# A decoder layer on eight cores: other places for the cache copies, and one bank for the last two down slices

## What was changed

Four things. The 14 copies of the first norm's loop and the one at gate slice 6 are gone from there. The first three residual rows and the norm's parameters are issued right after `("sy", 3)`, rows first. Ten copies more are issued in the attention units (`PT` 7 to 13, `PV` 7 to 9), and 46 are spread over `u` and `d` of the channel mix from its first `d` on, one for each 7.3 us of PE's work as the list reckons it. Down slices 6 and 7 of a tile are summed in one PSUM bank, and DVE adds once.

```diff
+        MIX_COPIES, COPY_US = 46, 7.3
...
-                FM += [("d", 6, tt), ("d", 7, tt)]
+                FM.append(("d", 7, tt))
...
+        for at, x in enumerate(FM):
+            if at < FM.index(("d", 0, 0)) or x[0] not in ("u", "d"):
+                continue
+            if spent >= paid and spent < MIX_COPIES * COPY_US:
+                FMC.add(x)
+                paid += COPY_US
+            spent += 0.45 if x[0] == "u" and x[3] == 4 else 1.73
...
-                        for fi in range(4):
-                            m = pe.matmul(ps[B.bank(key)][:, :], hid[G % 2][bi][:, fi, tt % 4 * 128:tt % 4 * 128 + 128], wdn_t[G % 2][:, fi, hf * 512:(hf + 1) * 512], start=(fi == 0), stop=(fi == 3))
+                        for sl in slices:
+                            for fi in range(4):
+                                m = pe.matmul(ps[B.bank(key)][:, :], hid[sl % 2][bi][:, fi, tt % 4 * 128:tt % 4 * 128 + 128], wdn_t[sl % 2][:, fi, hf * 512:(hf + 1) * 512],
+                                              start=(fi == 0 and sl == slices[0]), stop=(fi == 3 and sl == slices[-1]))
...
-                            dve.wait_ge(S["acc"], DNN["d", G - 1, tt, hf])
+                            dve.wait_ge(S["acc"], DNN["d", 5 if G == 7 else G - 1, tt, hf])
...
-                    if x[2] == 2 and x[1] % 2 == 0:
+                    if x[2] == 2 and x[1] % 2 == 0 and x[1] < 6:
                         copy_at(B.end(("g3", x[1], x[2])))
+                elif x == ("sy", 3):
+                    sp.wait_ge(S["yae"], 16)
+                    sp.wait_ge(S["yc"], 4 * NB)
...
+                    for k in range(3):
+                        sp_xf(k)
+                    for j in range(2):
+                        sp.dma_start(out=lnt[:, j, :], in_=lnp[j].partition_broadcast(128)).then_inc(S["d_lnt"], 16)
...
-                if x[0] == "S" and 1 <= x[1] < 16 or x[0] == "PT" and (x[1] < 7 or x[1] >= 16 and x[1] % 2) or x[0] == "PV" and (x[1] < 7 or x[1] in (18, 22)):
+                if x[0] == "S" and 1 <= x[1] < 16 or x[0] == "PT" and (x[1] < 14 or x[1] >= 16 and x[1] % 2) or x[0] == "PV" and (x[1] < 10 or x[1] in (18, 22)):
...
             for k in range(3, NT):
                 sp.wait_ge(S["wod"], 2 * (k - 3) + 2)
                 sp_xf(k)
-                if True:
-                    copy_at(B.end(("wo", k - 3, 0)))
...
             for x in FM:
-                if x[0] == "u" and x[1] > 0:
-                    if x[1] < 6 and UPN[x] * 3 % 7 < 3:
-                        copy_at(B.end(x) - 1)
-            while left:
-                copy_at(B.end(("u", 7, 0, 0)))
+                if x in FMC:
+                    copy_at(B.end(x if x[0] == "u" else x + (0,)) - 1)
+            assert not left
```

More of the change, by code:

```diff
@@ L508, in build_program @@
                     B.add(x + (hf,), B.ring(8), "acc", len(DNN))
+        FMC = set()
+        spent, paid = 0.0, 0.0
+        for at, x in enumerate(FM):
[5 more added lines that the diff above has]
+            spent += 0.45 if x[0] == "u" and x[3] == 4 else 1.73
         HID = {}
@@ L864, in pe_out @@
                     bi = min(tt // 4, 4)
[L865 to L869, removed]
+                    slices = (6, 7) if G == 7 else (G,)
+                    for sl in slices:
+                        if ("d", sl) not in seen:
+                            seen.add(("d", sl))
+                            pe.wait_ge(S["d_wdn%d" % (sl % 2)], 16 * (sl // 2 + 1))
+                        for name, done in HID[sl, bi].items():
+                            pe.wait_ge(S[name], done)
                     for hf in range(2):
@@ L1642, in sp_program @@
                 elif x[0] == "g":
-                    if x[2] == 2 and x[1] % 2 == 0:
+                    if x[2] == 2 and x[1] % 2 == 0 and x[1] < 6:
                         copy_at(B.end(("g3", x[1], x[2])))
+                elif x == ("sy", 3):
+                    sp.wait_ge(S["yae"], 16)
+                    sp.wait_ge(S["yc"], 4 * NB)
+                    sp.wait_ge(S["d_cstp"], 16)
+                    sp.wait_ge(S["d_csts"], 16)
+                    for k in range(3):
+                        sp_xf(k)
+                    for j in range(2):
+                        sp.dma_start(out=lnt[:, j, :], in_=lnp[j].partition_broadcast(128)).then_inc(S["d_lnt"], 16)
                 if x == ("PV", 7):
@@ L1655, in sp_program @@
                     copy_at(B.end(x))
[L1656 to L1663, removed]
             for k in range(3, NT):
```

## What the kernel has to compute

```python
z = x @ w_in                                   # conv parts, q/k/v of three head groups, gates
...
ya = merge of three dilated attentions         # the sample group's reads its caches
m  = sig(gc) * (yc @ w_conv_out) + sig(ga) * (ya @ w_attn_out)
x1 = layer_norm(ALPHA * x + m @ w_o)           # the first norm
x2 = layer_norm(ALPHA * x1 + relu(x1 @ w_up)**2 @ w_down)   # the channel mix, d_ff = 4096
new_kv = kv_all[:, -min(window, w + t_len):]   # the cache, shifted by 8 rows: a copy from HBM to HBM
```

## The kernel as it stood

| what | value |
|---|---|
| time, median of 3 | 1325.83 us |
| span of the profiled execution, slowest core | 1320.3 us |
| spans of the eight cores | 1303.4 to 1320.3 us |
| PE / DVE / ACT / POOL busy | 1124.2 / 712.6 / 446.4 / 265.7 us |
| q1 (SyncE's queue) / q0 (GpSimd's queue), share of 16 DMA engines | 39.9% / 36.4% |
| L1398, DVE add of a down slice, x238 | 162.5 us, mean 691 ns |
| copies of 1 MB, `kv2048s<-c` x64 | median 33.1 us from issue to landing |
| residual rows, `arena<-xm` x17 | median 20.9 us from issue to landing |
| 890 to 1000 us (channel mix) | PE busy 110.00 us, clock 1.00, DMA 0.97 |

### Profiler output for the unedited kernel

One profiled execution on the slowest core, in us unless ns is written; L12 is line 12 of the kernel. 1 busy time (PEld: TensorE's weight loads), 2 busy tenths in 40 slices (PEclk: granted clock), 3 DMA queues, 4 the chain that ended last, 5 costly groups with the idle time before them and its releaser, 6 DMA issues.

```text
span 1320.3 us, 22347 instructions; the slowest of 8 cores (1303.4 to 1320.3 us)
## 1 busy us (share of the span) xinstructions
PE 1124.2 (85%) x7192; PEld 567.6 (43%) x7192; DVE 712.6 (54%) x1256; ACT 446.4 (34%) x908; POOL 265.7 (20%) x236
## 2 busy tenths in 40 slices
PE   4679985598578768899999677799999999999993
PEld 1347644346234334344444333344444444444441
DVE  1433473375466576354445656563554637366897
ACT  0023443245423333242332445704223140414442
POOL 4434320241142234000000322300000000000434
PEclk9889998699789789899999889999999999999997
DMA  9997639964885868978858999339999999994122
GB/s 156 182 175 165 130 108 156 176 182 133 158 159 118 156 130 167 159 132 148 157 105 181 194 199 255 85 63 161 194 159 160 171 171 171 164 163 133 72 81 111
DMA packets 58131, 199.48 MB, mean 151 GB/s; under 512 B 6210, under 2 KB 18754, under 8 KB 52004
## 3 DMA queue, kind: packets, MB, share of 16 engines
q1 hardware_dynamic: 41252, 127.24, 39.9%
q0 software_dynamic: 16768, 70.82, 36.4%
HBM read 249.12 MB, written 106.89 MB: 270 GB/s over the span
## 4 chain that ended last, share of the span: by engine, by line
PE 63%; DMA 18%; DVE 8%; ACT 5%; issue 4%; POOL 2%; DVEq 0%; ACTq 0%; SPq 0%; POOLq 0%
PE ps L874 17%; PE ps L596 17%; PE ps L860 17%; DMA arena<-xm 8%; DMA arena<-xmt 4%; PE ps L630 3%; DMA v512p<-arena 2%; PE ps L747 2%; PE ps L654 2%; DMA arena<-tabm 2%; ACT arena L961 2%; DMA arena<-wao 1%; DVE arena L1195 1%; PE ps L648 1%; PE ps L669 1%
## 5 line engine op out<-in xcount | busy, mean ns | idle before, releaser
L596 PE MATMUL ps<-arena 128*128 128x512 bf16 (+2 forms) x1760 | 350.4, 355 | 76.4 <-DMA arena<-xmt 30.4
L596 PEld LDWEIGHTS ps<-arena 128*128 128x128 bf16 x1760 | 156.2, 101 | 256.2 <-issue 119.3
L860 PE MATMUL ps<-arena 128*128 128x512 bf16 (+1 forms) x1280 | 245.1, 351 | 0.8 <-ACT arena L1079 0.6
L874 PE MATMUL ps<-arena 128*128 128x512 bf16 x1088 | 240.3, 381 | 3.8 <-DVE arena L1386 2.9
L1398 DVE TENSOR_TENSOR arena<-ps,arena 128x512 f32<-128x512 f32 x238 | 162.5, 691 | 36.5 <-DVE arena L1398 32.0
L860 PEld LDWEIGHTS ps<-arena 128*128 128x128 bf16 x1280 | 115.6, 99 | 124.0 <-issue 5.7
L1089 ACT ACTIVATE arena<-ps 128x512 f32<-128x512 f32 (+1 forms) x160 | 82.2, 529 | 249.6 <-PE ps L860 249.0
L874 PEld LDWEIGHTS ps<-arena 128*128 128x128 bf16 x1088 | 106.3, 98 | 131.6 <-issue 6.9
L1386 DVE TENSOR_TENSOR arena<-arena 128x512 bf16<-128x512 f32 (+1 forms) x80 | 52.1, 651 | 152.8 <-ACT arena L1089 152.8
L961 ACT ACTIVATE arena<-ps,arena 128x256 bf16<-128x256 f32 x192 | 75.2, 476 | 117.8 <-DVE arena L1201 91.0
L1301 DVE TENSOR_TENSOR arena<-ps,arena 128x512 f32<-128x512 f32 x64 | 41.4, 687 | 98.2 <-PE ps L747 82.2
(11 more groups left out here) (133 smaller groups left out, 1098.8 us busy)
## 6 DMA issues: line engine op xcount, KB each, us to landing
kv2048s<-c SPq DMA_DIRECT2D x64, 1020.0 KB, 33.1
arena<-kv POOLq DMA_DIRECT2D x24, 1024.0 KB, 13.1
kv512s<-c SPq DMA_DIRECT2D x16, 1008.0 KB, 16.2
arena<-xm SPq DMA_DIRECT2D x17, 512.0 KB, 20.9
y<-arena SPq DMA_DIRECT2D x17, 512.0 KB, 2.6
arena<-wup POOLq DMA_DIRECT2D x8, 1024.0 KB, 19.2
arena<-wdn POOLq DMA_DIRECT2D x8, 1024.0 KB, 22.0
osc<-arena SPq DMA_DIRECT2D x16, 264.0 KB, 2.5
```

What stands on the lines that cost most here:

```text
L596: m = pe.matmul(ps[B.bank(key)][:, 0:n], w[:, kc, :], xsrc[:, kc, tok], start=(kc == 0), stop=(kc == KC - 1))
L860: m = pe.matmul(ps[B.bank(x)][:, 0:n], wup_t[G % 2][:, kc, fi * 128:(fi + 1) * 128], x1B[bi][:, kc, :], start=(kc == 0), stop=(kc == KC - 1))
L874: m = pe.matmul(ps[B.bank(key)][:, :], hid[G % 2][bi][:, fi, tt % 4 * 128:tt % 4 * 128 + 128], wdn_t[G % 2][:, fi, hf * 512:(hf + 1) * 512 ...
```

## A guess before measuring

It took residual-row loads to bound the first norm, PE the channel mix and DVE's additions the end. Saving 20 and 8 us and losing 8 us in attention gave 20 us less, 1306 us, range 1290 to 1326 us.

## Measured

The edit cost 2.7% of the run time.

The changed kernel takes 1361.78 us (median of 4 runs, 1360.59 to 1362.58) against 1325.95 us before: a ratio of 1.0268 with a 95% interval of 1.023 to 1.0306. It is slower by 36 us, where 1306 us was forecast. Ratios compare executions in the chip's faster state alone; now and then one half of the chip ran at a lower clock and the execution took longer.

A forecast was written before the change was run, and what follows sets the result against it.

The forecast's parts named there:

- The ten copies in the attention units: Second eight attention units: 70 us of transfers against some 40 us of room delay the next stage's loads, costing 8 us.
- The sign that was read wrongly: In the attention units GpSimd already waited 32.4 us for an attention output to land, behind copies on the same queue.
- The strongest way to the other side: Queue before attention outputs: 30 us surplus and lower clock surface, norm stage gives only 15 us: 1334 us; slower 0.13.
- The norm stage: First norm: without fourteen 1 MB copies beside residual rows, PE sets the pace, 5.5 us a tile; saves 20 us.
- The channel mix: Channel mix, bound by PE at full clock: 46 copies against 41, first down slice as new room, change nothing.
- The end: Kernel's end: shared bank drops 34 DVE additions, PE finishes about 5 us sooner, norm's backlog shrinks some 3: 8 us saved.

## Looking back

### Why the prediction was wrong

The main cause of the measured outcome is the place of the ten cache copies added to attention units 7 to 13. Alone in the kernel before, with all 96 copies still made, they cost 49 us (1374.2 against 1325.3 us). With ten copies left out of the changed kernel it took 1306.2 instead of 1361.8 us. That is 19 us faster than before, with 10 MB less to copy; with all 96 made and the ten moved to the gates and the channel mix, it took 1332.7 us.

**The ten copies in the attention units: the step that failed.** The prediction reckoned 70 us of transfers against 40 us of room there, and then let only 8 of the 30 us of surplus count, at one place: "What is late there delays the first loads of the next stage; I put 8 us on it." The stage grew by 52 us from slowest core to slowest core (37 to 59 us on each core by itself), six times as much. The runs show a loop in its place. The units' outputs leave through three buffers, so each unit waits for the store of three units earlier, and one late store stops DVE, then ACT, then PE, again and again. From 230 to 430 us DVE waited 46.6 us in four such waits, and the output stores took 13.5 us to land instead of 2.5 us. PE's granted clock was 0.65 from 280 to 320 us, where it had been 1.00. That the stage lost more than the surplus of 30 us fits waits in series with the units' own work and a slower clock, but no run separates the two, and the 30 us themselves were an estimate.

**Why a store is late: two things, not fully separated.** With the sixteen output stores moved from SyncE's queue to ScalarE's, all copies in place, the kernel took 1343.2 us: standing behind the copies, in the queue and in SyncE's program, is worth 18.6 us for these stores. In that run the small stores of the third head group's keys and values still stood behind the copies, and ACT waited 24.4 us for one of them, so the other 37 us are not full engines alone. With these stores moved too, they took 20 to 32 us to land on a queue without a copy, at a DMA share of 1.02 to 1.03, where one of them had landed in 1.8 us in the kernel before. So a queue of its own doesn't make a store quick while enough transfers are under way. The kernel took 1354.0 us all the same, and why it was slower than the one before it stays open. The Trainium skill, DMA: Bandwidth & Descriptors, section Issuing engines are not separate DMA queues, says that DMAs of scalar, sync and gpsimd end up on the same 16 engines and interleave; the 20 us on a queue without copies agree with that. It also says that issuing from several engines saves only the sequencer's time to initiate the DMAs, which is usually small beside the transfer. Here that time was not small: the stores' own issue is 0.33 us each, but one copy ahead of them took 9.49 us to issue and two took 13.08 us. How much of the 18.6 us is this and how much is order in the queue, no run separates.

**The sign that was read wrongly.** The prediction took GpSimd's 32.4 us before a load as a wait for one late attention output, behind copies on the same queue. The wait is at the end of all units, where GpSimd has to see everything landed before it loads the sample group's caches. It ended at 336.8 us, and the last output store had been issued at 333.9 us, so this store was not late: it landed in under 3 us. The wait is 32.3 us with the ten copies left out and 36.5 us in the changed kernel, so it hardly follows the loss. The time from issue to landing of the stores themselves, and the three buffers in the program, were what could have told.

**The strongest way to the other side, as it was named, was the right one.** It had the queue in front of the attention outputs, the whole surplus of 30 us and a lower clock, and put 1334 us and a chance of 0.13 for slower in all. With the 8 us of the end kept, its sum leaves about 1 us for the clock (1326 + 30 - 15 - 8 = 1333). It was nearer than the 8 us of the forecast and still short by 28 us. That the queue was named is to its credit; that it was led there by the wait of GpSimd is partly luck.

**The norm stage: the mechanism right, the size partly luck.** It was said that without copies beside them the residual rows come in time, PE sets the pace, and about 20 us come back. The rows land in 3.4 us instead of 20.9 us. The output projection takes 89.7 us instead of 112.6 us on the slowest cores; over all eight it took 102 to 114 us before, so a core gains 12 to 25 us. The prediction's own figures, 8 us a tile going to 5.5 us over fourteen tiles, make 35 us and not the 20 to 25 us that it wrote. The stage before took 6.6 us a tile on average over its 17 tiles, and not 8. The rows were also issued earlier, ahead of the norm's parameters, and no run separates that from the copies taken away.

**The channel mix: "nothing" holds nearly, core by core.** From the first to the last down matmul it takes 453.6 us on core 2, the slowest after, and took 452.6 us on the same core before. On core 3, the slowest before, it went from 446.3 to 452.0 us. The wait is for the last slice's w_down, asked for when buffers come free and landing 23.5 us later beside the copies. On core 2 PE waits 7.1 us for it, 3.7 us before, and then runs sixteen matmuls in 6.54 us instead of 3.45 us.

**The end: 8 us forecast, none found.** The prediction held DVE's backlog of additions to set the end. DVE adds 34 times less, but the shared bank alone has a ratio of 0.9992 (0.998 to 1.0005). From the last down matmul to the end it was 18.9 us and is 19.8 us. Behind the last up slice each tile goes through two additions, scale, ACT's norm, gamma and GpSimd's bias in turn. The chain of that run names 1.28 us for two additions, 1.25 us for the norm, 3.27 us for the last gamma and 2.34 us for the last bias. The additions that the shared bank saves were not what set the end.

**What stays open.** With the ten copies at the gates and in the mix the attention loss was gone, and two new waits came (6.1 us for gate weights, 12.7 us behind y stores that stood after the copies), 1332.7 us in all. All ten can't go into the mix in this order: the last copies would wait for matmuls that wait, over ACT and the four y buffers, for a y store that stands behind the same copies. Whether another order finds a free place for all 96 copies wasn't tried.

### What to carry to other kernels

Before moving bulk transfers to a stage that looks half idle, sum the transfers of that very stretch at the measured rate, and look for stores or loads that return a small ring of buffers to the compute loop there: if there is one, let the surplus count in full, and expect that it can cost more. Here fourteen copies taken out of one stage, with its rows issued earlier, gave 12 to 25 us back there, and ten put into another cost 49. Give the small stores on which a loop depends a queue without bulk copies, and don't expect the whole delay back: here 18.6 of 55.6 us came. Before a long wait is read as a late transfer, look when that transfer was issued: a wait of 32.4 us ended here under 3 us behind the issue of the store it was put down to.

### What the runs showed of the hardware

- Issuing a copy isn't always short. With few copies under way the instruction took 0.58 us on SyncE; with the copies backed up, one issue took 9.49 us and two took 13.08 us, and what stood behind them in SyncE's program was held up: an output that was complete at 312.7 us was stored from 318.0 us on.
- In the attention units nine copies from HBM to HBM of 1020 KB were issued back to back in 72.55 us in one run and in 50.77 us in another, 8.1 and 5.6 us each, at a DMA share of 1.02 to 1.04 and 174 to 177 GB/s. The pace at which copies are taken is no constant, even with the engines full.
- Stores of 128 KB on ScalarE's queue, with the output stores and no copy beside them, took 20 to 32 us in such a stretch; on SyncE's queue behind copies two of that size took 34 and 47 us. Before, one landed in 1.8 us at a share of 0.47, and one in 5.6 us at 0.97, when the engines were at 0.37 soon after. So the transfers still under way count, and not the share alone.
